# A hybrid decoder step: products of two recurrences regrouped by tile shape, and cache pooling moved to VectorE

### What is the reference?

```python
def _rwkv7_step(S, inp):            # 4 heads of 64
    r_t, w_t, k_t, v_t, kk_t, a_t = inp
    sa = jnp.einsum('bhij,bhj->bhi', S, -kk_t)
    S = (S * w_t[:, :, None, :] + sa[..., None] * (kk_t * a_t)[:, :, None, :]
         + v_t[..., None] * k_t[:, :, None, :])
    return S, jnp.einsum('bhij,bhj->bhi', S, r_t)

def _mlstm_step(carry, inp):        # 4 heads of 64, chunks of 64 rows
    ...
    a = jnp.einsum('bhtd,bhsd->bhts', qc, kc) * jnp.exp(dmat - m_t[..., None])
    sc = jnp.exp(inter - m_t)
    num = sc[..., None] * jnp.einsum('bhij,bhtj->bhti', C, qc) + jnp.einsum('bhts,bhsi->bhti', a, vc)
    den = sc * jnp.einsum('bhj,bhtj->bht', n, qc) + jnp.sum(a, axis=-1)
    h = num / jnp.maximum(jnp.abs(den), jnp.exp(-m_t))[..., None]
    ...

def _nsa_compress(kv_full, wpos, wc, kc_g):   # sample: 8 x 32 pages of 128 rows, by page_table
    blk = kv_full[:, :nc * 64].reshape(B, nc, 64, *kv_full.shape[2:])
    c = jnp.einsum('bnlcgd,lcgd->bncgd', blk, wpos)
    c = jnp.einsum('bncgd,cgde->bncge', c, wc)
    return _rms_norm(c[:, :, 0], kc_g), c[:, :, 1]
```

### What was edited?

Recurrences: products that add into the same bank are issued grouped by tile shape (all 64x64, then all 128x64, or the other way) instead of head by head, also in the sample tile; where a bank's first product clears it, only the first on each set of partitions has `start`. The mask product of the mLSTM gates is issued earlier, next to products of full shape.

Pooling: a gather now puts one block of 64 rows on a partition: 32 gathers of 128 pieces of 8 rows (2048 values), two steps of the weave each. VectorE multiplies by the position weights of these 8 rows, held alike on all partitions and loaded for each eighth of a block by ScalarE's queue, and adds rows into one of four sums. TensorE only turns the sums at the end, eight transposes into two banks. Counts of semaphores follow and are left out below.

```diff
--- before.py
+++ after.py
@@ -287,20 +288,21 @@
 
 
         xin = arena.take(P, 3, D)
-        QG = arena.take(P, 4, 1024)
-        WPs = arena.take(P, 1024)
-        PG = arena.take(P, 2, 256)
+        QG = arena.take(P, 4, 2048)
+        WPs = arena.take(P, 2, 2048)
+        BP = arena.take(P, 4, 512)
         CTb = arena.take(P, 2, NB * 64)
-        page_i = arena.take(P, NB, 8).bitcast(I32)
-        page_f = arena.take(P, NB * 8)
+        page_i = arena.take(P, 4).bitcast(I32)
+        page_b = arena.take(P, 4)
+        page_f = arena.take(P, 32)
         page_u = page_f.bitcast(U32)
         pquart_i = arena.take(P, NB).bitcast(I32)
         same = arena.take(P, 7, P)
         prow = arena.take(P, 1)
-        steps4, steps32 = arena.take(P, 31), arena.take(P, 3)
+        steps4, steps2 = arena.take(P, 31), arena.take(P, 63)
         prest = arena.take(P, 2)
         intake_end = arena.at
-        GATHERS = NB * 8
+        GATHERS, POOLED_BANKS = 32, 2
 
         def load_of(m):
 
@@ -781,18 +783,22 @@
                 v.due(h_made)
 
 
+        def load_wpos(eng, l):
+
+            eng.eng.dma_start(WPs[:, l % 2], I["nsa_wpos"][0].rearrange("(a t) c g d -> a (t c g d)", t=8)[l:l + 1].broadcast_to([P, 2048]),
+                              allow_slow_non_contiguous=True).then_inc(wpos_in[l % 2], 16)
+
         def tables_act(act):
             for h in range(4):
                 act.eng.dma_start(pquart_i[h:P:4], I["page_table"].rearrange("b p -> p b"),
                                   allow_slow_non_contiguous=True).then_inc(tables_in, 16)
-                act.eng.dma_start(page_i[32 * h:32 * h + 32], I["page_table"].rearrange("b (q o h) -> h o b q", o=1, h=4)[h].broadcast_to([32, NB, 8]),
+                x, y = divmod(h, 2)
+                act.eng.dma_start(page_i[64 * x + y:64 * x + 64:2], I["page_table"].rearrange("(q x) p -> x p q", x=2)[x],
                                   allow_slow_non_contiguous=True).then_inc(tables_in, 16)
                 yield
-            for h in range(8):
-                act.eng.dma_start(WPs[16 * h:16 * h + 16], I["nsa_wpos"][0].rearrange("(a t) c g d -> a (t c g d)", t=4),
-                                  allow_slow_non_contiguous=True).then_inc(tables_in, 16)
-                if h % 4 == 3:
-                    yield
+            for l in range(2):
+                load_wpos(act, l)
+                yield
 
         def intake_sp(sp):
             def rows(i):
@@ -824,7 +830,7 @@
 
         def intake_gp(gp):
             gp.wait_ge(page_rows_made, 1)
-            pages = I["cache_nsa_cmp"][0].rearrange("p (l t) c g d -> (p l) (t c g d)", t=4)
+            pages = I["cache_nsa_cmp"][0].rearrange("p (l t) c g d -> (p l) (t c g d)", t=8)
             for g in range(GATHERS):
                 if g >= 4:
                     gp.wait_ge(pages_used, g - 3)
@@ -839,16 +845,16 @@
                 turn_pe(pe, i)
                 yield
             yield
-            for g in range(GATHERS):
-                pe.wait_ge(pages_summed, g + 1)
-                if g % 8 == 0:
-                    pe.wait_ge(ring.read, ring.freed())
-                    b = ring.next()
-                for half in range(2):
-                    o = half * 64 + g % 8 * 8
-                    ins = pe.eng.matmul(b[:, o:o + 8], PG[:, g % 2, half * P:(half + 1) * P], sel8, start=True, stop=True, skip_group_check=True)
-                ins.then_inc(ring.full if g % 8 == 7 else partials_used, 1)
-                yield
+            for _ in range(2 * GATHERS):
+                yield
+            for half in range(POOLED_BANKS):
+                pe.wait_ge(groups_pooled, 2 * half + 2)
+                pe.wait_ge(ring.read, ring.freed())
+                b = ring.next()
+                for c in range(2):
+                    for q in range(2):
+                        ins = pe.eng.transpose(b[:, (2 * c + q) * P:(2 * c + q + 1) * P], BP[:, 2 * half + q, c * P:(c + 1) * P], ident)
+                ins.then_inc(ring.full, 1)
             yield
             yield
 
@@ -858,8 +864,15 @@
             for i in range(3, 9):
                 turn_act(act, i)
                 yield
-            for _ in range(1 + GATHERS + 2):
-                yield
+            yield
+            for slot in range(2 * GATHERS):
+                l, late = divmod(slot, 8)
+                if late == 1 and 1 <= l < 7:
+                    act.wait_ge(pages_used, 4 * l)
+                    load_wpos(act, l + 1)
+                yield
+            yield
+            yield
 
         def intake_dve(v):
             e, ring = v.eng, v.ring(intake_v)
@@ -868,18 +881,21 @@
             for i in range(3, 7):
                 turn_dve(v, i)
                 yield
-            v.wait_ge(tables_in, 16 * 17)
+            v.wait_ge(tables_in, 16 * 9)
             v.wait_ge(steps_made, 1)
-            for j, steps in enumerate((steps4, steps32)):
+            for j, steps in enumerate((steps4, steps2)):
                 e.tensor_reduce(prest[:, j:j + 1], steps, AX.X, ALU.add).then_inc(vector_done, 1)
                 v.wait_ge(vector_done, v.done(vector_done))
             e.tensor_tensor(prest, prest, prow.broadcast_to([P, 2]), ALU.add).then_inc(vector_done, 1)
             e.tensor_copy(quarter, pquart_i).then_inc(vector_done, 1)
-            e.tensor_copy(page_f, page_i.rearrange("p b q -> p (b q)")).then_inc(vector_done, 1)
+            e.tensor_copy(page_b, page_i).then_inc(vector_done, 1)
             v.wait_ge(vector_done, v.due(vector_done, 3))
             e.tensor_scalar(quarter, quarter, 4.0, prest[:, 0:1], ALU.mult, ALU.add).then_inc(vector_done, 1)
-            e.tensor_scalar(page_f, page_f, 32.0, prest[:, 1:2], ALU.mult, ALU.add).then_inc(vector_done, 1)
+            e.tensor_scalar(page_b, page_b, 2.0, prest[:, 1:2], ALU.mult, ALU.add).then_inc(vector_done, 1)
             v.wait_ge(vector_done, v.due(vector_done, 2))
+            for l in range(8):
+                e.tensor_scalar(page_f[:, 4 * l:4 * l + 4], page_b, 8.0, float(l), ALU.mult, ALU.add).then_inc(vector_done, 1)
+            v.wait_ge(vector_done, v.due(vector_done, 8))
             e.tensor_copy(quarter_u, quarter).then_inc(vector_done, 1)
             e.tensor_copy(page_u, page_f).then_inc(vector_done, 1)
             v.wait_ge(vector_done, v.due(vector_done, 2))
@@ -888,33 +904,38 @@
                 turn_dve(v, i)
                 yield
 
-            def pooled_out(q):
+            for g in range(GATHERS):
+                l, q = divmod(g, 4)
+                x, a = QG[:, g % 4], BP[:, q]
+                v.wait_ge(gather_in[g % 4], v.due(gather_in[g % 4], 16))
+                if q == 0:
+                    v.wait_ge(wpos_in[l % 2], v.due(wpos_in[l % 2], 16))
+                for half in range(2):
+                    t = slice(1024 * half, 1024 * half + 1024)
+                    e.tensor_tensor(x[:, t], x[:, t], WPs[:, l % 2, t], ALU.mult).then_inc(vector_done, 1)
+                v.wait_ge(vector_done, v.due(vector_done, 2))
+                yield
+                e.tensor_tensor(x[:, 0:1024], x[:, 0:1024], x[:, 1024:2048], ALU.add).then_inc(vector_done, 1)
+                v.wait_ge(vector_done, v.done(vector_done))
+                if l:
+                    e.tensor_tensor(x[:, 0:512], x[:, 0:512], x[:, 512:1024], ALU.add).then_inc(vector_done, 1)
+                    v.wait_ge(vector_done, v.done(vector_done))
+                    e.tensor_tensor(a, a, x[:, 0:512], ALU.add).then_inc(pages_summed, 1)
+                else:
+                    e.tensor_tensor(a, x[:, 0:512], x[:, 512:1024], ALU.add).then_inc(pages_summed, 1)
+                v.wait_ge(pages_summed, g + 1)
+                v.eng.sem_inc(pages_used, 1)
+                if l == 7:
+                    e.tensor_tensor(a[:, 0:256], a[:, 0:256], a[:, 256:512], ALU.add).then_inc(groups_pooled, 1)
+                    v.wait_ge(groups_pooled, q + 1)
+                yield
+            yield
+            for half in range(POOLED_BANKS):
                 v.wait_ge(ring.full, v.due(ring.full))
                 b = ring.next()
-                e.tensor_copy(CTb[:, :, q * 64:(q + 1) * 64], b[:, 0:P].rearrange("p (h k) -> p h k", h=2)).then_inc(ring.read, 1)
-                v.wait_ge(ring.read, ring.n)
-                v.eng.sem_inc(blocks_pooled, 1)
-            for g in range(GATHERS):
-                q = QG[:, g % 4]
-                v.wait_ge(gather_in[g % 4], v.due(gather_in[g % 4], 16))
-                e.tensor_tensor(q, q, WPs, ALU.mult).then_inc(vector_done, 1)
-                v.wait_ge(vector_done, v.done(vector_done))
-                e.tensor_tensor(q[:, 0:512], q[:, 0:512], q[:, 512:1024], ALU.add).then_inc(vector_done, 1)
-                v.wait_ge(vector_done, v.done(vector_done))
-                if g >= 2:
-                    p = g - 2
-                    if p % 8 == 7:
-                        v.wait_ge(ring.full, 9 + p // 8 + 1)
-                    else:
```

(111 more changed lines are left out.)

### What does the profiler show before the change?

One profiled execution on the slowest core, in us unless ns is written; L12 is line 12 of the kernel. 1 busy time (PEld: TensorE's weight loads), 2 busy tenths in 40 slices (PEclk: granted clock), 3 DMA queues, 4 the chain that ended last, 5 costly groups with the idle time before them and its releaser, 6 DMA issues.

```text
span 3727.7 us, 51474 instructions
## 1 busy us (share of the span) xinstructions
PE 3459.8 (93%) x20462; PEld 2564.5 (69%) x20462; DVE 1557.2 (42%) x3864; ACT 639.6 (17%) x1528; POOL 303.0 (8%) x396
## 2 busy tenths in 40 slices
PE   8999899999999999998787967988889999999998
PEld 5666565666567777676565744444578999999998
DVE  3444603223322333313644457753366555344333
ACT  1000011001010100011223325650112111211111
POOL 3111100000000000000001001000013340000000
PEclk9999999999999999998678878999999999999999
DMA  7565554232334333333417313113025776456775
GB/s 184 174 186 174 168 147 121 85 101 71 89 104 128 101 95 86 96 102 94 89 48 199 119 52 105 42 31 129 15 91 183 229 243 196 127 178 202 236 236 189
DMA packets 628072, 488.73 MB, mean 131 GB/s; under 512 B 92996, under 2 KB 587964, under 8 KB 623356
## 3 DMA queue, kind: packets, MB, share of 16 engines
q1 hardware_dynamic: 590156, 400.06, 36.4%
q0 software_dynamic: 13824, 67.12, 5.7%
q10 hardware_dynamic: 23856, 18.27, 1.6%
HBM read 419.85 MB, written 70.73 MB: 132 GB/s over the span
## 4 chain that ended last, share of the span: by engine, by line
PE 83%; DVE 9%; issue 2%; DMA 2%; SPq 2%; ACT 1%; DVEq 0%; ACTq 0%
PE psum L4466 21%; PE psum L411 17%; PE psum L421 9%; PE psum L442 7%; PE psum L451 4%; PE psum L3785 3%; PE psum L1419 2%; DVE arena L3640 1%; PE psum L3549 1%; PE psum L3559 1%; PE psum L3538 1%; PE psum L3943 1%; PE psum L4058 1%; PE psum L2723 1%; DVE arena L3659 1%
## 5 line engine op out<-in xcount | busy, mean ns | idle before, releaser
L4466 PE MATMUL psum<-arena 128*128 128x192 f32 (+1 forms) x5544 | 877.7, 320 | 22.7 <-DVE arena L4604 10.4
L4466 PEld LDWEIGHTS psum<-arena 128*128 128x128 f32 x5544 | 859.4, 191 | 40.6 <-DVE arena L4604 19.0
L411 PE MATMUL psum<-arena 128*128 128x384 f32 (+1 forms) x2112 | 682.3, 478 | 18.4 <-DMA arena<-in_rw_a 10.2
L411 PEld LDWEIGHTS psum<-arena 128*128 128x128 f32 x2112 | 398.1, 193 | 246.5 <-issue 19.2
L421 PE MATMUL psum<-arena 128*128 128x384 f32 (+1 forms) x1056 | 332.8, 472 | 0.0
L442 PE MATMUL psum<-arena 128*128 128x384 f32 (+3 forms) x816 | 269.7, 487 | 6.0 <-DVE arena L559 6.0
L421 PEld LDWEIGHTS psum<-arena 128*128 128x128 f32 x1056 | 197.3, 190 | 113.0 <-issue 0.7
L442 PEld LDWEIGHTS psum<-arena 128*128 128x128 f32 (+1 forms) x816 | 152.6, 191 | 101.5 <-issue 23.2
L4604 DVE SCALAR_TENSOR_TENSOR arena<-psum,arena 128x192 f32<-128x192 f32 (+1 forms) x336 | 113.7, 345 | 162.5 <-PE psum L4466 161.1
L451 PE MATMUL psum<-arena 128*128 128x264 f32 (+3 forms) x576 | 136.9, 399 | 0.0
L3785 PE MATMUL psum<-arena 128*128 128x384 f32 (+1 forms) x384 | 127.4, 490 | 7.3 <-issue 7.3
(11 more groups left out here) (599 smaller groups left out, 3937.7 us busy)
## 6 DMA issues: line engine op xcount, KB each, us to landing
arena<-in_ffa_up SPq DMA_DIRECT2D x132, 512.0 KB, 5.3
arena<-in_ffb_up SPq DMA_DIRECT2D x88, 512.0 KB, 4.3
arena<-in_ffa_down SPq DMA_DIRECT2D x48, 704.0 KB, 4.6
arena<-ws SPq DMA_DIRECT2D x44, 768.0 KB, 6.4
arena<-in_w_in SPq DMA_DIRECT2D x27, 1024.0 KB, 5.8
arena<-in_ffb_down SPq DMA_DIRECT2D x48, 384.0 KB, 3.6
ws<-arena SPq DMA_DIRECT2D x22, 768.0 KB, 5.8
arena<-ws SPq DMA_DIRECT2D x24, 576.0 KB, 5.1
```

Of the source, the lines that this page charges most:

```text
L411: ins = mm(b[:, 0:n], w[:, g, k], hC[:, k, 0:n], start=(k == 0), stop=(k == KD - 1))
L4466: ins = pe.eng.matmul(out, left[:, k], right[:, k], start=(first and k == 0), stop=(k == n - 1), skip_group_check=True)
```

### What were the times without the change?

| | before |
|---|---|
| time, median of 3 | 3733.87 us (3730.16 to 3740.94) |
| span of the profiled execution | 3727.7 us |
| TensorE busy (its weight loads) | 3459.8 us, 93% (2564.5 us, 69%) |
| VectorE, ScalarE, GpSimd busy | 1557.2, 639.6, 303.0 us |
| DMA over the span | mean 131 GB/s |
| chain that ended last | TensorE 83%, VectorE 9%, DMA 2%, issue 2% |

### Faster or slower?

Change in run time: -3.8%.

| | before | after |
|---|---|---|
| median | 3732.01 us (3724.86 to 3740.94, 4 runs) | 3594.49 us (3586.61 to 3596.44, 4 runs) |
| ratio | | 0.9622, 95% interval 0.9603 to 0.9640 |

What follows compares the result with a forecast made beforehand. TensorE was taken as the bound in passes 0 and 1, busy 188.5 of 200 us. Pooling 35, less 8 for early waits, plus 72 for recurrences and 5 for sample tile and gates: 104 us off, 3630 us, range 3592 to 3672.

Steps and rivals of the forecast that it cites:

- early waits give back 8 us: Pooling: early waits for a gather of double size or for the position weights may cost 8 us of the saving.
- 5 us per chunk: Recurrences: numerators and denominators fall from 4.1 to 1.5 us, X2 2.1 to 0.9, output product 2.5 to 1.3.
- 72 us of 80 count: Recurrences: sixteen chunks give 80 us, but the four in pass 2 count about 60%, leaving 72 us off.
- about 5 us with the gates: Sample tile and gates: their regrouped products add about 5 us to the saving.
- Pooling 35 us off: Pooling: 64 x 0.5 = 32 us, less about 2 for eight transposes, plus some 5 of TensorE idle time.
- The way to the other side: Pooling: late gates hold TensorE some 3 us in 64 steps, regrouping gains little; about 3790 us, chance of slower 0.03.

### Why the prediction fell short of the saving

The kernel takes 3594.5 us where 3630 were forecast, at the lower edge of the range of 3592 to 3672. Direction and both mechanisms were right; two terms of the sum failed. The term "early waits give back 8 us" had the wrong sign: pass 0 gave 42 us where 27 were forecast. And the regrouping was sized by its own products alone: passes 1 and 2 gave 74 us where 60 were forecast. With the stage behind (21 us for 17) that is the whole of the 33 us that were missed.

**The main cause.** Two thirds of the saving, 93 of 137 us, come from regrouping the products of the recurrences: with the products head by head again and the new pooling kept, the kernel took 3687.4 us. In the mLSTM chunks it is the change of tile shape from product to product that cost the time, and not the adding into one place: with the shapes alternating there but additions 7 to 9 products apart, a chunk takes 4.34 us to the next dense product, against 4.48 before and 1.46 with the shapes grouped, and the kernel took 3644.2 us, 50 us more than with all of them grouped. Column halves play a small part: grouped by shape but in runs on one half the chunk takes 2.03 us. For the rest of the 93 us (the RWKV chain, the sample tile and the gates) the same cause is argued, not shown by a run of its own: in the RWKV output product before, a pair with the other shape on both sides took the same 0.26 us (1485.38 to 1485.64), while the next pair, followed by one of its own shape that adds into the same place, took 0.17 us (1485.64 to 1485.81). The Trainium skill, in "TensorEngine Tiling (Array Packing)", Key Properties, states that changing the tiling mode, and not just the tile, drains TensorE, and that tiles operate independently; the runs agree in the price, with 0.24 to 0.26 us per pair of records where the shape alternates and about 0.07 where it doesn't.

**"5 us per chunk."** The forecast for the regrouped products themselves was right: the time from each record's start to the next, summed over the chains' products, fell by 80.7 us in 16 chunks, 5.04 each (mLSTM 47.8, and of RWKV the output product 19.5, X2 12.6, the state product 0.8). That X2 gains less (0.79 us a chunk for 1.2) and the mLSTM more (2.99 for 2.6) cancels out.

**"72 us of 80 count."** The forecast counted twelve chunks in full and four, beside sparse attention (the prediction calls that stage pass 2), at 60%. This was too low. Passes 1 and 2, with the twelve chunks, gave 74 us where 60 were forecast: 61 from the products, 13 from their neighbours. In pass 2 the up and projection products, unchanged in number, took about 7 us less (325.5 to 318.1, summed the same way), and the granted clock of the pass rose from 0.98 to 0.99. In the two passes together TensorE was granted half clock (1.2 of 2.4 GHz) for 65 us before and 37 after; with the products head by head again it was 78 us, and 65 with the shapes alternating in the mLSTM chunks alone (one profiled execution each). So this share belongs to the regrouping too; by estimate, 28 us less at half clock are worth up to half of that, 14 us. One such stretch before began at 1476 us, after 4 us of pairs of alternating shape in an mLSTM chunk: the 16 dense records behind it took 7.18 us, the 16 ahead of the chunk 4.47. After, the only one inside pass 2 (near 1486 us) stands behind a wait of 2.6 us for VectorE. In the stage behind, where links of the chain wait, the discount was about right: TensorE's busy time fell 32 us, the stage 21.

**The sample tile, "about 5 us with the gates."** The products of the sample tile fell by 9.6 us (the mLSTM part 14.1 to 6.9, in both partly at half clock; the RWKV part 6.3 to 3.9), all in the stage where a third is lost again.

**"Pooling 35 us off."** About right: 64 steps of 0.45 us (5.61 to 5.16) are 29, one wait of 10.0 us for VectorE became one of 4.1, and eight transposes cost 0.9 us, 34 us in all.

**"Early waits give back 8 us."** The forecast set 8 us aside for waits on the first larger gathers and the position weights. This term had the wrong sign: the start gained 9.6 us, and with this pass 0 gave 42 us in place of 27. The only new wait there is 2.6 us for weights of the dense product. The page table had been spread over the partitions by four loads of 2048 words, each word a piece of 4 bytes; these loads now have 128 words, the rows of x come earlier, and TensorE's waits for them fell from 11.0 to 4.6 us. Most of the other 3 us are clock: behind the longer wait before, TensorE ran at half clock (1.2 of 2.4 GHz), and eight transposes took 1.97 us where they take 1.04 after. With the old loads added to the changed kernel the waits were 10.5 us and 7.6 of the 9.6 us came back at that point; the kernel's time, 3598.9 us, is too close to 3594.5 to show it in the total. The diff showed the new loads, but only the large ones were costed. The Trainium skill's "DMA: Bandwidth & Descriptors", Specifications, gives 512 bytes as the least transfer for line rate; the trace agrees in direction: the kernel with 8192 fewer packets under 512 bytes (92996 to 84804) has its rows earlier.

**The way to the other side** (VectorE held up by gathers of double size and TensorE behind it) did not happen: the DMA share in pass 0 rose from 0.59 to 0.67, and the gathers came in time, four ahead; VectorE's waits in pass 0 show none for them. The 3790 us named for this way do not follow from its own terms: 64 waits of 3 us less the 35 us of pooling make about 3890 us.

### What carries over to other kernels?

Where small products of two tile shapes feed the same bank, issue all of one shape and then all of the other, and put neighbours on different column halves: here that made the same records 3.7 times as fast (4.10 to 1.12 us). Expect more than the products' own time where the granted clock had fallen among them: here 13 us on top of 61. Count such changes of shape on the timeline at the pace of records, not by their busy time, since busy times overlap. When a change touches a start-up stage, count the pieces of each load and not its bytes alone: here 32 KB in words of 4 bytes held up 4 MB of rows, and put back they cost 7.6 us at that point.

### What did the runs show of the hardware that was not expected?

A pair of records costs 0.24 to 0.26 us where the shape changes at every product, whether or not the products add into one place, and 0.07 us where it doesn't (1.12 us for 16 pairs). Column halves that alternate are worth 0.57 us per chunk of 32 records with the shapes grouped, and 0.14 us (with additions spaced as well) with the shapes alternating: most of what alternating halves gain is hidden while the shape changes. The 128x8 products of the RWKV sample tile, all of one shape, whose only edit is an order in which neighbours alternate between the halves (with the same weights, loaded for each), went from 49 to 30 ns a record (6.3 to 3.9 us for 128).
